# Laying out and multiplying a prompt's compression pairs one block earlier, on other engines

## The chip, the cores and the metric

The kernel runs on one core of a Trainium2 chip. The metric is the device time of one execution in microseconds, as the median of several runs. Times of single steps come from one profiled execution, and are counted from the start of its span.

## The reference, cut to what matters

The program is one step of a two-layer decoder for a prompt of 512 tokens and eight sampled tokens that share weights. In each layer, one projection feeds three branches: sparse attention, a short gated convolution A (3 taps) and a convolution C (31 taps). The attention's compressed branch needs compressed keys and values of the prompt:

```python
def compress_blocks(k, w1, b1, w2, b2, pe):
    ch = k.reshape(B, nch, CMP_STRIDE, G, D).transpose(0, 1, 3, 2, 4).reshape(B, nch, G, CMP_STRIDE * D)
    half = CMP_STRIDE * D
    h = (jnp.einsum('bngf,fh->bngh', ch[:, :-1], w1[:half])
         + jnp.einsum('bngf,fh->bngh', ch[:, 1:], w1[half:])
         + (pe.reshape(-1) @ w1 + b1))
    return jnp.einsum('bngh,hd->bngd', jax.nn.silu(h), w2) + b2
y_a, st_a = causal_dwconv(a_c * a_in, hist_a, lp['conv_a_w'])        # branch A: (a_b * y_a) @ w_a_out
y_c, st_c = causal_dwconv(c_val * jax.nn.sigmoid(c_gate), hist_c, lp['conv_c_w'])
```

With `CMP_STRIDE` 16 and 512 tokens there are 32 chunks; `D` is 64, and there are two groups `G` for the keys and two for the values.

## The kernel before, in words

Everything is written out by hand for five engines: TensorE, VectorE, ScalarE, GpSimd and SyncE, which issues the transfers. The work of a layer is cut into blocks. Each engine has its own list of instructions in a block, waits on semaphores within it, and all engines meet at the block's end. The tile `z` holds the input projection of all 520 tokens, transposed: 20 rows of tiles with 128 partitions each. The stretch of interest is three blocks that follow the projection, once per layer.

**Convolution block (line 808).** TensorE turns the six key and value tiles of `z` back into rows, in five row tiles of up to 128 tokens (line 841, and the gates on line 843); ScalarE copies each turn out of the matmul memory into `nat` (line 876), from which SyncE writes outputs (lines 822 to 825). Behind the five row tiles, TensorE turns the convolution states `st_a` and `st_c`, which SyncE loaded at the block's start (lines 811, 812), into `pn` (lines 849, 852); then it multiplies the position vectors `pe` with `w1` (line 859, "the position products") and turns the ends of both convolutions' inputs (lines 864, 865). ScalarE copies the position products to `cb` (line 887). VectorE makes the inputs `u_a` and `u_c`, waits for the turned states, copies them to `us_a` and `us_c` (lines 904 to 909), computes the taps of convolution A (lines 916, 918), multiplies the result into `oac` (line 919), fills `k_new` and `q_blk`, scales the queries (line 928) and `w2` (line 930), adds up `cbias` (lines 935, 936), and last copies the turned ends to `ends` (lines 938, 939). SyncE waits for these and issues four transfers of ends (lines 827 to 830). GpSimd has nothing to do.

**Compression block (line 972).** VectorE and ScalarE lay out the pairs: `side_by_side` (line 963) copies, for keys or values, even and odd tokens of each group of `z` side by side into `pairs`, four copies of 64x256 on each engine, read with stride. TensorE spreads the norm factor (line 978), waits for all eight copies, does the sixteen products of `w1` and `pairs` (line 983), and later the second products (lines 987, 988). VectorE and ScalarE cross over queries and keys between the two halves of the partitions in the meantime (`cross_over`, line 970, five copies on each), and VectorE copies the spread `factor` (line 1009). Behind the products come small steps: halves to `first` and `second` (lines 1014, 997), sums (1016, 1017), tanh (999), the product for the hidden values (1021), the second products, then `ck` on ScalarE (1001) and `cv` on VectorE (1023).

**Attention block (line 1067).** SyncE first loads two bias tables `toep_h` (line 1071), then more weights; TensorE scores, and works on gate products in between (line 1141).

Of the kernel before, what the change touches and what calls it, by code (L numbers as in the profile page):

```python
# [117 lines left out]
def build(nc, A, O):  # L118
# [5 lines left out]
    def sem(name):  # L124
        s = owner[-1].enter_context(nc.semaphore(name))
        sems.append(s)
        return s
# [31 lines left out]
    with stack:  # L159
# [624 lines left out]
        for L in range(DEPTH):  # L784
          with phase_semaphores():
# [11 lines left out]
            gate_n = sb(upto_b2, f"gate_n{L}", [P, QT, NG_W])  # L797
            with ExitStack() as scope:
# [8 lines left out]
                st_tr, end_tr, end_ready, outs = (sem(n) for n in ("st_tr", "end_tr", "end_ready", "outs"))  # L807
                with nc.Block() as block:
                    @block.sync
# [23 lines left out]
                    def _(e):  # L833
                        n = 0
                        for t in range(5):
                            w = P if t < 4 else NB
                            for q in range(2):
# [9 lines left out]
                        e.wait_ge(st_l, 32)  # L847
                        for c in range(2):
                            e.transpose(pn[:, 0, c * 16:(c + 1) * 16], st_a[:, c * P:(c + 1) * P], ident[0:16, 0:16])
                        for q in range(2):  # L850
                            for c in range(2):
                                mm = e.transpose(pn[:, 1, (2 * q + c) * 120:(2 * q + c + 1) * 120], st_c[:, q, c * P:(c + 1) * P], ident[0:120, 0:120])
                        mm.then_inc(st_tr, 1)

# [5 lines left out]
                        mm.then_inc(pem, 1)  # L860
                        e.wait_ge(ua_ready, 1)
# [7 lines left out]
                    def _(e):  # L869
# [18 lines left out]
                        mm.then_inc(cbs, 1)  # L888

                    @block.vector  # L890
                    def _(e):
# [27 lines left out]
                        link(e.tensor_tensor(oac[:, 4:6, :], y_a[:], z[:, Z_A + 2:Z_A + 4, :], ALU.mult))  # L919
                        link(e.tensor_copy(k_new[:, 0, :], z[:, Z_K + 2, SEQ:]))  # L920
# [16 lines left out]
                        e.wait_ge(end_tr, 1)  # L937
                        e.tensor_copy(ends[0:10, 0, :], pg[0:10, 0, 0, 0:256]).then_inc(end_ready, 1)
                        e.tensor_copy(ends[:, 1, :], pg[0:38, 0, 1, 0:256]).then_inc(end_ready, 1)
# [3 lines left out]
            with phase_semaphores(), ExitStack() as outer:  # L943
              with ExitStack() as scope:
                ck = sb(outer, "ck", [P, NCH])
                cv = sb(outer, "cv", [NCH, P])
                pairs = sb(scope, "pairs", [P, 8, 4, NCH])
# [3 lines left out]
                pr_used, comp, half2, pre, thd, hid = (sem(n) for n in (  # L951
                    "pr_used", "comp", "half2", "pre", "thd", "hid"))
# [3 lines left out]

                def side_by_side(e, kv):

                    for q in range(2):
                        for g in range(2):  # L960
                            src = z[g * HD:(g + 1) * HD, Z_K + kv, 0:SEQ].rearrange("p (n i q) -> p q i n", i=8, q=2)[:, q]
                            dst = pairs[q * HD:(q + 1) * HD, :, 2 * kv + g, :]
                            (e.copy(dst, src) if e is nc.scalar else e.tensor_copy(dst, src)).then_inc(pr_used, 1)
# [8 lines left out]
                with nc.Block() as block:  # L972
                    @block.tensor
                    def _(e):
# [5 lines left out]
                        e.wait_ge(pr_used, 8)  # L980
                        for kv in range(2):
                            for i in range(8):
                                mm = e.matmul(pg[:, 0, 0, kv * 64:(kv + 1) * 64], w1[:, kv, i, :], pairs[:, i, 2 * kv:2 * kv + 2, :],
                                              start=i == 0, stop=i == 7)
                        mm.then_inc(comp, 1)
# [5 lines left out]
                    def _(e):  # L991
                        side_by_side(e, 1)
# [3 lines left out]
                        for g in range(2):  # L996
                            e.copy(second[g * 64:(g + 1) * 64, :, 0:NCH], src[64:128, :, g, :]).then_inc(half2, 1)
# [1459 lines left out]
```

## Time and profile before

| | us |
|---|---|
| median of 3 runs (lowest, highest) | 3025.49 (3023.48, 3027.71) |
| the profiled execution | 3019.5 |
| its span, first to last instruction | 3017.7 |
| TensorE busy | 2709.6 (90%) |
| VectorE busy | 1536.0 (51%) |
| ScalarE busy | 891.9 (30%) |
| GpSimd busy | 273.8 (9%) |

The span is the time from the first to the last instruction of the profiled execution; the time of that execution is a little longer. A busy share is an average over all stages. For a change in one stage the timeline of that stage is read: which engine ends last in a block, and what it waited for. In the rows below PE is TensorE, DVE VectorE, ACT ScalarE, POOL GpSimd, and SPq SyncE's queue of transfers; L859 is line 859 of the kernel. One 32-bit matmul leaves two records.

### The profile page before, as it was taken

The numbers are of one execution on the slowest core, as the hardware profiler recorded it, in microseconds if no ns is written. First come the engines' busy times: TensorE is split into PE (matmuls) and PEld (weight loads), VectorE is DVE, ScalarE is ACT, GpSimd is POOL, SyncE is SP. The second block draws the span as 40 slices with busy tenths as digits, with TensorE's granted clock in tenths as the row PEclk, the third lists the DMA queues.
The fourth block names the chain that finished last, engine by engine and source line by source line (L and its number), as shares of the span: only waits on it lengthen the run. The fifth ranks groups of instructions, "written<-read, shape, count | busy, mean of one in ns | idle before, by whom it ended". The sixth has DMA issues, their size and how long they took to land. (4 is left out here: it accounts for less than half of the span.)

```text
span 3017.7 us, 49886 instructions
## 1 busy us (share of the span) xinstructions
PE 2709.6 (90%) x19400; PEld 2428.3 (80%) x19400; DVE 1536.0 (51%) x3298; ACT 891.9 (30%) x1971; POOL 273.8 (9%) x184
## 2 busy tenths in 40 slices
PE   5989989999899679999989799899988977799997
PEld 3977868877589569999979688778767976799997
DVE  4345657757454354553243466677574343554523
ACT  2123336630113142222221233466101223322221
POOL 1002310000003030000020022000000121200001
PEclk8988999988799789999989799899897988799998
DMA  6332236533343212333333322455243350233331
GB/s 176 96 124 71 75 98 181 182 118 85 85 133 125 92 57 78 90 94 91 92 79 91 112 79 75 152 174 185 67 97 101 107 180 24 62 91 92 89 97 53
DMA packets 486425, 312.85 MB, mean 104 GB/s; under 512 B 111732, under 2 KB 464312, under 8 KB 485664
## 3 DMA queue, kind: packets, MB, share of 16 engines
q1 hardware_dynamic: 449328, 299.70, 33.4%
q10 hardware_dynamic: 36864, 9.98, 1.4%
q8 instruction: 155, 2.54, 0.3%
q14 instruction: 78, 0.64, 0.1%
HBM read 290.37 MB, written 28.07 MB: 106 GB/s over the span
## 5 line engine op out<-in xcount | busy, mean ns | idle before, releaser
L341 PE MATMUL pg<-act_hi,w_lo 128*128 128x260 f32 x2304 | 481.2, 291 | 68.4 <-DVE act_lo L432 45.7
L341 PE MATMUL pg<-act_hi,w_hi 128*128 128x260 f32 x2304 | 474.3, 288 | 0.0
L341 PE MATMUL pg<-act_lo,w_hi 128*128 128x260 f32 x2304 | 473.5, 288 | 0.0
L303 DVE TENSOR_TENSOR w_lo<-w_raw,w_hi 128x1024 fp32r<-128x1024 f32 x218 | 268.5, 1232 | 396.7 <-ACT w_hi L295 396.7
L341 PEld LDWEIGHTS pg<-act_hi,w_lo 128*128 128x128 f32 x2304 | 365.5, 194 | 78.0 <-DVE w_lo L303 35.1
L341 PEld LDWEIGHTS pg<-act_hi,w_hi 128*128 128x128 f32 x2304 | 365.5, 194 | 0.0
L341 PEld LDWEIGHTS pg<-act_lo,w_hi 128*128 128x128 f32 x2304 | 365.1, 194 | 0.0
L295 ACT CAST w_hi<-w_raw 128x1024 fp32r<-128x1024 f32 x218 | 228.3, 1048 | 423.9 <-PE pg L341 349.2
L1392 DVE COPY pair<-pg 64x256 f32<-64x256 f32 x512 | 218.5, 427 | 103.6 <-PE pg L1487 60.0
L1487 PE MATMUL pg<-pair,w 128*128 128x256 f32 x1024 | 262.2, 380 | 0.0
L1392 ACT COPY pair<-pg 64x256 f32<-64x256 f32 x512 | 186.8, 365 | 150.1 <-PE pg L1469 87.4
L1487 PEld LDWEIGHTS pg<-pair,w 128*128 128x128 f32 x1024 | 175.8, 191 | 13.8
L1469 PE MATMUL pg<-ident,ring 128*128 128x128 f32 x1024 | 159.4, 281 | 27.1 <-DMA ring<-in_cache_kv 14.0
L1469 PEld LDWEIGHTS pg<-ident,ring 128*128 128x128 f32 x1024 | 123.8, 144 | 68.6 <-ACT pair L1392 28.7
L1141 PE MATMUL pg<-act_hi,w_lo 128*128 128x260 f32 x512 | 159.9, 312 | 0.0
L378 POOL TENSOR_TENSOR sq_hi<-sq_hi 128x520 f32<-128x520 f32 x48 | 70.0, 1459 | 860.5 <-ACT sq_hi L370 858.9
L1141 PE MATMUL pg<-act_lo,w_hi 128*128 128x260 f32 x512 | 146.7, 287 | 0.0
L1141 PE MATMUL pg<-act_hi,w_hi 128*128 128x260 f32 x512 | 146.6, 286 | 0.0
L341 PE MATMUL pg<-hid_hi,w_lo 128*128 128x260 f32 x704 | 142.1, 283 | 0.0
L341 PE MATMUL pg<-hid_hi,w_hi 128*128 128x260 f32 x704 | 141.5, 282 | 0.0
L341 PE MATMUL pg<-hid_lo,w_hi 128*128 128x260 f32 x704 | 141.5, 282 | 0.0
L1520 PE MATMUL pg<-act_f,w_raw 128*128 128x260 f32 x512 | 133.7, 421 | 3.3 <-DVE room L1860 2.6
(422 smaller groups left out, 4499.0 us busy)
## 6 DMA issues: line engine op xcount, KB each, us to landing
ring<-in_cache_kv SPq DMA_DIRECT2D x496, 128.0 KB, 2.3
w_raw<-in_w_ffn_in SPq DMA_DIRECT2D x88, 512.0 KB, 3.8
w_raw<-in_w_in SPq DMA_DIRECT2D x80, 512.0 KB, 4.1
cmem<-in_cache_mem SPq DMA_DIRECT2D x16, 1024.0 KB, 11.9
w_raw<-in_w_ffn_out SPq DMA_DIRECT2D x32, 512.0 KB, 3.7
gate_scratch<-z SPq DMA_DIRECT2D x32, 260.0 KB, 2.3
G<-gate_scratch SPq DMA_DIRECT2D x32, 260.0 KB, 5.2
win<-in_cache_win SPq DMA_DIRECT2D x16, 512.0 KB, 5.4
```

Source lines behind the costliest of these rows:

```text
L295: (e.copy(dst, src) if e is nc.scalar else e.tensor_copy(dst, src)).then_inc(whi_ready, 1)
L303: e.tensor_tensor(w_lo[:, n % 2, :], w_raw[:, v % RING, :], w_hi[:, n % 2, :].bitcast(F32), ALU.subtract).then_inc(w_ready, 1)
L341: mm = e.matmul(pg[:, ts, h, 0:wd], w[:, wk], x[:, k0 + k, at:at + wd], start=first and k == 0 and n == 0, stop=last and k == kn - 1 and n ...
L378: e.tensor_tensor(self.acc, self.acc, self.square_of(c), ALU.add).then_inc(sq_used, 2 if c == 1 else 1)
L1141: mm = e.matmul(pg[:, 1, h, 0:HALF], w[:, at_ % 2, k * P:(k + 1) * P], x[:, k, h * HALF:(h + 1) * HALF], start=k == 0 and m == 0, stop=k = ...
L1392: mm = copy(pair[q * HD:(q + 1) * HD, j % 2, :, g, 32 * r:32 * r + 32], src[:, q])
L1469: mm = e.transpose(pg[:, 0, m % 2, x * P:(x + 1) * P], ring[:, n % 2, 4 * r + x, kv * P:(kv + 1) * P], ident[:])
L1487: mm = e.matmul(pg[:, 1, n % 2, kv * 256:(kv + 1) * 256], w1[:, kv, 2 * r + i, :], pair[:, m // 4 % 2, 2 * r + i, :, :].rearrange("p g n - ...
L1520: mm = e.matmul(pg[:, 1, h, 0:HALF], w_raw[:, v % RING, k * P:(k + 1) * P], act_f[:, k, h * HALF:(h + 1) * HALF], start=k == 0, stop=k == ...
```

## The change

The pairs' buffer moves from the compression block to the convolution block, where GpSimd makes all eight copies, each waiting for the one before; TensorE does the sixteen products there, behind the position products and ahead of the turned ends. Product results now lie beside the position products in the matmul memory. TensorE turns the states ahead of the third row tile. GpSimd also does the product into `oac`, behind its copies and behind a semaphore of VectorE's first `k_new` copy. ScalarE copies the ends, behind `cb`. In the compression block, crossing over and the factor's copy move behind the small steps, and ScalarE waits for VectorE's clearing of `second`.

```diff
+            pairs = sb(upto_b2, f"pairs{L}", [P, 8, 4, SEQ // STRIDE])
...
+                def side_by_side(e, kv):
+                    for q in range(2):
+                        for g in range(2):
+                            if kv + q + g > 0:
+                                e.wait_ge(paired, 4 * kv + 2 * q + g)
+                            src = z[g * HD:(g + 1) * HD, Z_K + kv, 0:SEQ].rearrange("p (n i q) -> p q i n", i=8, q=2)[:, q]
+                            dst = pairs[q * HD:(q + 1) * HD, :, 2 * kv + g, :]
+                            e.tensor_copy(dst, src).then_inc(paired, 1)
+
                 with nc.Block() as block:
+                    @block.gpsimd
+                    def _(e):
+                        side_by_side(e, 0)
+                        side_by_side(e, 1)
+                        e.wait_ge(paired, 8)
+                        e.wait_ge(gated_a, 1)
+                        e.tensor_tensor(oac[:, 4:6, :], y_a[:], z[:, Z_A + 2:Z_A + 4, :], ALU.mult)
...
                         for t in range(5):
                             w = P if t < 4 else NB
+                            if t == 2:
+                                e.wait_ge(st_l, 32)
+                                for c in range(2):
+                                    e.transpose(pn[:, 0, c * 16:(c + 1) * 16], st_a[:, c * P:(c + 1) * P], ident[0:16, 0:16])
+                                for q in range(2):
+                                    for c in range(2):
+                                        mm = e.transpose(pn[:, 1, (2 * q + c) * 120:(2 * q + c + 1) * 120], st_c[:, q, c * P:(c + 1) * P], ident[0:120, 0:120])
+                                mm.then_inc(st_tr, 1)
...
-                        e.wait_ge(st_l, 32)
-                        for c in range(2):
-                            e.transpose(pn[:, 0, c * 16:(c + 1) * 16], st_a[:, c * P:(c + 1) * P], ident[0:16, 0:16])
...
                         mm.then_inc(pem, 1)
+                        e.wait_ge(paired, 8)
+                        for kv in range(2):
+                            for i in range(8):
+                                e.matmul(pg[:, 1, 1, kv * 64:(kv + 1) * 64], w1[:, kv, i, :], pairs[:, i, 2 * kv:2 * kv + 2, :],
+                                         start=i == 0, stop=i == 7)
                         e.wait_ge(ua_ready, 1)
...
                         mm.then_inc(cbs, 1)
+                        e.wait_ge(end_tr, 1)
+                        e.copy(ends[0:10, 0, :], pg[0:10, 0, 0, 0:256]).then_inc(end_ready, 1)
+                        e.copy(ends[:, 1, :], pg[0:38, 0, 1, 0:256]).then_inc(end_ready, 1)
...
-                        link(e.tensor_tensor(oac[:, 4:6, :], y_a[:], z[:, Z_A + 2:Z_A + 4, :], ALU.mult))
-                        link(e.tensor_copy(k_new[:, 0, :], z[:, Z_K + 2, SEQ:]))
+                        e.tensor_copy(k_new[:, 0, :], z[:, Z_K + 2, SEQ:]).then_inc(gated_a, 1)
...
-                        e.wait_ge(end_tr, 1)
-                        e.tensor_copy(ends[0:10, 0, :], pg[0:10, 0, 0, 0:256]).then_inc(end_ready, 1)
-                        e.tensor_copy(ends[:, 1, :], pg[0:38, 0, 1, 0:256]).then_inc(end_ready, 1)
...
                         mm.then_inc(rn_bc, 1)
-                        e.wait_ge(pr_used, 8)
-                        for kv in range(2):
-                            for i in range(8):
-                                mm = e.matmul(pg[:, 0, 0, kv * 64:(kv + 1) * 64], w1[:, kv, i, :], pairs[:, i, 2 * kv:2 * kv + 2, :],
-                                              start=i == 0, stop=i == 7)
-                        mm.then_inc(comp, 1)
                         e.wait_ge(hid, 1)
...
                     @block.scalar
                     def _(e):
-                        side_by_side(e, 1)
-                        cross_over(e, 1)
-                        e.wait_ge(comp, 1)
-                        src = pg[:, 0, 0, 0:128].rearrange("p (k g n) -> p k g n", k=2, g=2)
+                        src = pg[:, 1, 1, 0:128].rearrange("p (k g n) -> p k g n", k=2, g=2)
                         for g in range(2):
+                            if g == 0:
+                                e.wait_ge(cleared, 1)
...
                         e.activation(thp[:], first[:, :, 0:NCH], ACT.Tanh, scale=0.5).then_inc(thd, 1)
+                        cross_over(e, 1)
                         e.wait_ge(cmp2, 1)
...
-                        link(e.memset(second[:], 0.0))
-                        side_by_side(e, 0)
-                        e.wait_ge(rn_bc, 1)
-                        e.tensor_copy(S["factor"][:], N0.bc)
-                        cross_over(e, 0)
-                        e.wait_ge(comp, 1)
+                        e.memset(second[:], 0.0).then_inc(cleared, 1)
...
+                        cross_over(e, 0)
+                        e.wait_ge(rn_bc, 1)
+                        e.tensor_copy(S["factor"][:], N0.bc)
                         e.wait_ge(cmp2, 1)
```

## Rows read from the trace of the kernel before

**Rows 1.** Timeline (start, us), convolution block, first layer, VectorE and SyncE.

```profile
206.79 0.18 DVE L904 COPY us_a<-pn 128x16 f32<-128x16 f32 x1 [6.40 <-PE pn L852]
...
207.69 9.62 SPq L824 DMA_DIRECT2D out_kv_sample<-nat  x1
...
215.46 1.24 DVE L919 TENSOR_TENSOR oac<-y_a,z 128x1040 f32<-128x1040 f32 x1
...
220.30 0.40 DVE L939 COPY ends<-pg 38x256 f32<-38x256 f32 x1
220.73 0.24 SPq L827 DMA_DIRECT2D out_conv_a_prompt<-ends  x1
...
221.94 0.31 SPq L830 DMA_DIRECT2D out_conv_c_sample<-ends  x1
```

**Rows 2.** The same timeline, TensorE.

```profile
200.31 1.54 PE L841 MATMUL pa<-ident,z 128*128 128x128 f32 x6
...
205.27 0.39 PE L849 MATMUL pn<-ident,st_a 16*128 16x16 f32 x2
...
205.59 1.06 PE L852 MATMUL pn<-ident,st_c 120*128 120x120 f32 x4
...
206.44 6.84 PE L859 MATMUL pg<-vecs,w 128*128 128x2 f32 x32
...
213.73 0.42 PE L865 MATMUL pg<-ident,u_c 128*38 128x128 f32 x1
```

**Rows 3.** The same timeline, compression block, first layer.

```profile
222.83 0.11 DVE L1006 MEMSET second<- 128x66 f32 x1 [2.13 <-PEq L808]
...
225.09 0.70 DVE L1009 COPY factor<-pn 128x520 f32<-128x520 f32 x1 [0.52 <-PE pn L978]
225.35 2.69 ACT L970 COPY z<-z 64x512 f32<-64x512 f32 x5
...
225.38 7.09 PE L983 MATMUL pg<-pairs,w 128*128 128x64 f32 x32 [0.32 <-ACT pairs L963]
225.81 1.76 DVE L970 COPY z<-z 64x512 f32<-64x512 f32 x5
232.50 0.44 ACT L997 COPY second<-pg 64x64 f32<-64x64 f32 x2 [4.46 <-PE pg L983]
...
234.14 0.63 PE L987 MATMUL pa<-pairs,w 128*128 128x32 f32 x2 [1.67 <-DVE pairs L1021]
...
235.37 0.28 DVE L1023 TENSOR_TENSOR cv<-pa,b2row 32x128 f32<-32x128 f32 x1 [1.29 <-PE pa L988]
235.92 0.83 SPq L1071 DMA_DIRECT2D toep_h<-toep_scratch  x2
```

**Rows 4.** Windows, compression block, both layers: busy us by engine, clock, DMA.

```profile
222.75:235.92 13.17, 10.56 (x46) 9.79 (x46) 5.48 (x17) 6.15 (x13) 0.00 (x0) 0.50 0.15 55
...
1699.20:1712.36 13.16, 10.56 (x46) 9.78 (x46) 5.46 (x17) 6.15 (x13) 0.00 (x0) 0.50 0.14 50
```

**Rows 5.** Tile st_c: ns min/median/max, starts; landing in us.

```profile
L812 SPq DMA_DIRECT2D st_c<-in_state_conv_c x2: 424/442/459, 197.3 to 1673.5; - x2
...
DMA to landing us min/median/max: 2.8/2.9/3.0
```

**Rows 6.** Page, costliest groups: count, busy us, mean ns, idle before.

```profile
L1392 ACT COPY pair<-pg 64x256 f32<-64x256 f32 x512 | 186.8, 365 | 150.1 <-PE pg L1469 87.4
```

**Rows 7.** Groups of instructions on GpSimd, by form.

```profile
L303 POOL TENSOR_TENSOR w_lo<-w_raw,w_hi 128x1024 fp32r<-128x1024 f32 x30 | 71.5, 2384 | 2.4
...
L295 POOL CAST w_hi<-w_raw 128x1024 fp32r<-128x1024 f32 x30 | 31.1, 1037 | 565.8 <-POOLq L972 317.6 <-PE pg L1141 248.2
```

**Rows 8.** Timeline, cross-attention block, GpSimd's strided copy and VectorE beside it.

```profile
1042.27 1.22 DVE L2240 TENSOR_TENSOR px<-px,dnx 128x1024 f32<-128x1024 f32 x1
1042.51 1.09 POOL L2195 COPY pxT<-qx 128x32 f32<-128x32 f32 x1
```

**Rows 9.** The same view, 2 us of the second layer's attention block.

```profile
1716.00:1718.00 2.00, 2.00 (x15) 1.95 (x13) 0.00 (x0) 1.16 (x6) 0.00 (x0) 0.77 0.90 246
```

More of the change, by code:

```diff
@@ L807, in build @@
                 st_tr, end_tr, end_ready, outs = (sem(n) for n in ("st_tr", "end_tr", "end_ready", "outs"))
-                with nc.Block() as block:
+                paired, gated_a = sem("paired"), sem("gated_a")
+                def side_by_side(e, kv):
[6 more added lines that the diff above has]
+                            e.tensor_copy(dst, src).then_inc(paired, 1)
+                with nc.Block() as block:
+                    @block.gpsimd
[5 more added lines that the diff above has]
+                        e.tensor_tensor(oac[:, 4:6, :], y_a[:], z[:, Z_A + 2:Z_A + 4, :], ALU.mult)
                     @block.sync
@@ L845, in _ @@
                                 n += 1
-                        e.wait_ge(st_l, 32)
-                        for c in range(2):
-                            e.transpose(pn[:, 0, c * 16:(c + 1) * 16], st_a[:, c * P:(c + 1) * P], ident[0:16, 0:16])
[L850 to L853, printed above, removed]
                         e.wait_ge(w1l, 64)
@@ L946, in build @@
                 cv = sb(outer, "cv", [NCH, P])
-                pairs = sb(scope, "pairs", [P, 8, 4, NCH])
                 first = sb(scope, "first", [P, 2, NCH + 1])
@@ L950, in build @@
                 thp = sb(scope, "thp", [P, 2, NCH])
-                pr_used, comp, half2, pre, thd, hid = (sem(n) for n in (
-                    "pr_used", "comp", "half2", "pre", "thd", "hid"))
+                cleared, half2, pre, thd, hid = (sem(n) for n in (
+                    "cleared", "half2", "pre", "thd", "hid"))
                 cmp2, ck_ready, cv_ready = (sem(n) for n in ("cmp2", "ck_ready", "cv_ready"))
@@ L955, in build @@
                 N0 = S["norm0"]
[L957 to L963, printed above, removed]
                 def cross_over(e, g):
@@ L1005, in _ @@
                         link = lambda i: dve_chain(e, i)
-                        link(e.memset(second[:], 0.0))
-                        side_by_side(e, 0)
-                        e.wait_ge(rn_bc, 1)
-                        e.tensor_copy(S["factor"][:], N0.bc)
-                        cross_over(e, 0)
-                        e.wait_ge(comp, 1)
-                        src = pg[:, 0, 0, 0:128].rearrange("p (k g n) -> p k g n", k=2, g=2)
+                        e.memset(second[:], 0.0).then_inc(cleared, 1)
+                        src = pg[:, 1, 1, 0:128].rearrange("p (k g n) -> p k g n", k=2, g=2)
                         for g in range(2):
```

## The prediction, made before the changed kernel was run

> **What bounds the kernel now.** The busy table of the page says little here: TensorE is busy over most of the span, but the change touches two short blocks of each layer, so I went to the timeline of just those blocks, the convolution block and the compression block behind it. A block ends when its last engine is done, and none starts the next one earlier; so the question in each is which engine comes last.
>
> In the convolution block of the first layer two engines work one after the other. VectorE has to wait for the turned states and starts its long chain at 206.79; at 220.70 it ends with the two copies of the ends, and only then SyncE issues its last four transfers, the last of them from 221.94 to 222.25 [rows 1]. That is the last work of the block; the next block starts 0.50 later, at 222.75. TensorE is done long before: its last turn ends at 214.15 [rows 2]. So VectorE's chain, then SyncE's issues, set this block's end, and TensorE idles for 8 us at its end.
>
> In the compression block it is the other way round. The sixteen products of the pairs (32 records) take 225.38 to 232.47 on TensorE, and VectorE and ScalarE, both done with crossing over by 228.04, wait for them; then a short chain of small steps runs to 235.65 [rows 3]. The block takes 13.17 us in the first layer and 13.16 in the second [rows 4], so I work out the first and count it twice.
>
> **Convolution block, step by step.** (1) The states are turned ahead of the third row tile. Before, their six turns run from 205.27 to 206.65; the third tile's turns begin at 200.31 [rows 2]. The new turns run 200.31 to 201.69, if the states have landed: the second transfer is issued at 197.3 and lands a median 2.9 later, 200.2 [rows 5], so there is a cover of 0.1 us only, and if it fails the loss is that wait. VectorE starts at 201.83, the same 0.14 behind them as now, instead of 206.79: 4.96 earlier. Behind the six turns on TensorE's queue stand the turns of tiles three to five; they, ScalarE's copies of them and the first output transfer come 1.38 later. TensorE's next products then start where they did, since it does the same work in another order: 206.44, end 213.28 [rows 2]. SyncE's stuck issue (9.62 us at 207.69) is over at 217.31 [rows 1]; even 1.38 later, and with one short issue behind it, that is ahead of the ends.
>
> (2) VectorE loses the product into oac, 1.24, and the two copies [rows 1]. Its chain, without counting the copies, ends by 220.70 - 4.96 - 1.24 = 214.50 (cbias, near its end, waits for the copies of the position products, which stay where they are, a little behind 213.28).
>
> (3) TensorE gains the pairs' products behind the position products: 213.28 + 7.09 = 220.37, at the duration they have now [rows 3]. The ends are queued behind them: from 213.28 to 214.15 now [rows 2], 0.87, so 221.24.
>
> (4) ScalarE copies the ends: the trace has no such copy on it; between 0.22 (a 64x64 copy from the same memory, two in 0.44 [rows 3]) and 0.40 (VectorE's own [rows 1]); I take 0.365, the ScalarE copy of 256 columns from that memory [rows 6]. Two of them and a start of 0.03: 222.00. SyncE's four issues take 220.73 to 222.25 now, 1.52 [rows 1]: 223.55. **The block ends 1.30 later than now.** What was VectorE's end is now TensorE's: the late thing has changed owner.
>
> (5) GpSimd lays out the pairs: eight copies of 64x256 with strided reading, from about 197, where the block starts, each behind the last. TensorE asks for them at 213.28, so eight copies are hidden up to 2.04 us each. No row shows this copy on GpSimd. From below, its one-input cast takes 1037 ns for 1024 columns [rows 7], so 0.26 for 256; from above, the only strided copy on it takes 1.09 us for 32 elements [rows 8], which as a price per element would be 8.7 us. I take 0.60, the two-input rate of 2384 ns per 1024 [rows 7] on 256, because that copy of 32 elements was waiting and not working: it ended at 1043.60, 0.11 after VectorE's two-input operation that started before it ended at 1043.49 [rows 8]. Eight times 0.60 end at 202 alone, and at 211.7 if each waits out a VectorE operation as long as the product into oac (1.24) as well: still hidden. The product into oac costs GpSimd 2.42 (2384 ns for 1040 columns instead of 1024), from 210.7 on, behind VectorE's y_a: cost nothing, because TensorE's path runs to 221. The added wait on VectorE's first k_new copy stands only in GpSimd's queue, with nothing behind it.
>
> **Compression block.** TensorE starts it with the spread of the norm factor, done by 225.09, when VectorE's copy of it starts now [rows 3]. VectorE's clearing of the small buffer, for which ScalarE now waits, is over at 222.94 [rows 3]. From 222.97 on, the small chain that now takes 232.50 to 234.14 (1.64) [rows 3] reaches the second products at 224.61; these wait for the spread to 225.1 and end near 226.3. That is not the end any more: VectorE crosses over from 224.57 (1.76), copies the factor (0.70) and adds the row (0.28) [rows 3]: 227.4 with the starts. ScalarE crosses over behind its tanh, from about 224.3 (2.69) [rows 3], and finishes ck, an operation like VectorE's row, at about 227.3. So the last work ends at 227.4 where it ended at 235.65: **8.3 us less**. The pair copies and the 7.09 of products are out of the block; the crossing is the new bound.
>
> Sum: 8.3 - 1.3 = 7.0 per layer, 14.0 for two. The profiled execution took 3019.5 (span 3017.7), 6.0 below the median of the three runs; on it the sum gives 3005.5, on the median 3025.5 - 14.0 = **3011.5 us**. About 0.2% (6.0 us) is what a measurement of this kernel can tell from no change.
>
> Behind the blocks I cost nothing. The next block's first transfer is issued at 235.92 [rows 3], and would be at about 229.0, nearer to the outputs, which come 1.4 later than now. Transfers fill 0.15 of the compression block's 13.17 us [rows 4], 2.0 in all; if all of that stood in front of the first bias table, VectorE's first step would be 2.0 late, at worst 4.0 for two layers (3015.5). I take nothing, because TensorE has gate products to work on there that do not need the table.
>
> **The rivals.** *GpSimd and VectorE hold each other up.* GpSimd's copy in [rows 8] stood still until VectorE's operation was over. If the reverse holds too, each GpSimd instruction puts its length into VectorE's chain: at 0.60, 214.50 + 8 x 0.60 + 2.42 = 221.7, still ahead of 223.55. From 0.83 each VectorE ends the block. At 1.09, the whole length of that row, it ends at 225.6, 2.1 later per layer: gain 4.9 per layer, **3015.7**; from 1.32 each the gain is under 0.2%. Against: VectorE has a wait for the states in which GpSimd can work, and some of its operations read the matmul memory and not the common one. The Trainium skill, "SBUF — State Buffer", section "Who interferes with whom", says that a GpSimd instruction that reads SBUF and a VectorE one with two SBUF inputs exclude each other for the whole instruction, whichever comes second standing still. By that rule this rival's stall is real and only its length is open; the trace agrees with one half of it, the 0.11 us above.
>
> *GpSimd's strided copy is as slow as the row says at face value* (the other side). TensorE waits in front of the products: with 8 copies of x from 197, the gain is gone at 197 + 8x = 213.3 + 7.0, x = 2.9 us. At 8.7 us the pairs are done at 266.6, TensorE is 53.3 late, and each layer loses 46.3: **3118**. For it: there is no clean row of a strided copy. Against: the 0.11 us above, and 0.60 is far from 2.9.
>
> *The clock comes up earlier.* The compression block runs at a granted clock of 0.50 (1.2 GHz) in both layers [rows 4], and the clock is up in the block after only from about 1716.9 in the second layer (0.77 over 1716 to 1718 [rows 9]), 4.5 us into it. With the products right behind the position products TensorE works 14 us without a pause. If that brings the higher level (2.4 GHz) by the next block, half of 4.5 is saved per layer: **3007.0**. Against: 10.56 busy us of 13.17 in the compression block did not raise it [rows 4].
>
> **Chances.** Forecast 0.78; holding up 0.10 (0.06 faster, 0.04 within 0.2%); slow copy 0.07 (0.06 slower, 0.01 within, where x lies near 2.9); clock 0.05. A forecast cut short by several small delays, 0.02, counts as no change. Faster 0.87, same 0.07, slower 0.06. The range goes from the clock case (less a us for the run) to the lock case with copies near 1.3 us: 3006 to 3019.
>
> **What would show it.** Right: VectorE's us_a copies some 5 us earlier; the products starting directly behind the position products, with no wait on GpSimd; compression block near 4.9 us instead of 13.2, its last work the cv row or ck; convolution block 1.3 longer, ended by SyncE behind ScalarE's ends. Wrong: GpSimd copies over 0.8 us with VectorE operations lengthened (first rival), or a TensorE wait on pairs before the products (second); a clock over 0.5 in these blocks (third); or states that land after 201.

## The result, and the profile after

The changed kernel took 2999.57 us (median of three runs, 2999.54 to 3006.7) against 3025.49 before: a ratio of 0.9925, 95% interval 0.9904 to 0.9945. That is 25.9 us faster where 14.0 were forecast, and below the stated range. Two further comparisons gave 0.9952 (0.9938 to 0.9966) and 0.9927 (0.9912 to 0.9942), by the medians 15.8 and 21.0 us. Single executions of either kernel scatter by 10 to 14 us, so the steps are judged by the two blocks in the traces: from the issue of the first state transfer to that of the first bias table.

| trace | two blocks, first layer | second layer | position products | rest of the span |
|---|---|---|---|---|
| before | 39.02 | 39.29 | 6.84, 6.84 | 2939.4 |
| changed | 29.25 | 29.69 | 4.61, 3.89 | 2938.8 |

The blocks account for 9.77 + 9.60 = 19.4 us, against 14.0 in the forecast. So 2.7 per layer are missing in the sum, and all of them are in the convolution block. Its timeline in the first layer of the changed kernel (start us, duration, engine, line, operation; the block starts at 201.78):

```profile
201.80 7.53 POOL L818 COPY pairs<-z 64x256 f32<-64x256 f32 x8 [119.90 <-POOLq L782]
...
203.45 1.67 DVE L925 SCALAR_TENSOR_TENSOR u_c<-thc,z 128x1040 f32<-128x1040 f32 x1
...
205.31 1.06 PE L863 MATMUL pn<-ident,st_c 120*128 120x120 f32 x4
...
206.51 0.18 DVE L932 COPY us_a<-pn 128x16 f32<-128x16 f32 x1 [0.36 <-PE pn L863]
...
210.38 4.61 PE L879 MATMUL pg<-vecs,w 128*128 128x2 f32 x32
...
213.07 9.48 SPq L844 DMA_DIRECT2D out_kv_sample<-nat  x1
...
214.85 7.07 PE L884 MATMUL pg<-pairs,w 128*128 128x64 f32 x32
...
216.51 2.41 POOL L827 TENSOR_TENSOR oac<-y_a,z 128x1040 f32<-128x1040 f32 x1 [7.19 <-DVE k_new L947]
...
216.66 2.53 DVE L952 TENSOR_SCALAR q_blk<-z 64x32 f32<-64x32 f32 x2
...
221.19 0.16 DVE L963 TENSOR_TENSOR cbias<-cbias,vecs 128x2 f32<-128x2 f32 x1
...
222.59 1.46 SPq L845 DMA_DIRECT2D out_win_sample<-nat  x1
...
223.08 0.36 ACT L916 COPY ends<-pg 38x256 f32<-38x256 f32 x1
224.09 0.28 SPq L847 DMA_DIRECT2D out_conv_a_prompt<-ends  x1
...
225.29 0.42 SPq L850 DMA_DIRECT2D out_conv_c_sample<-ends  x1
```

The forecast had the block end 1.30 later than [rows 1]. It ended 1.42 earlier: SyncE's last issue stood at 25.35 us into the block before, and stands at 225.71 - 201.78 = 23.93 now. VectorE's us_a copies start 4.7 into the block instead of 9.9, as forecast. The products of the pairs take 7.07, as forecast, with no wait on GpSimd. The position products are what the forecast did not have: 4.61 instead of the 6.84 of [rows 2], and they start 8.60 into the block instead of 9.54. The windows over that stretch show why (us, then busy us of TensorE, its weight loads, VectorE, ScalarE and GpSimd, the granted clock, and transfers):

```profile
208.00:209.00 1.00, 1.00 (x5) 1.00 (x6) 0.90 (x4) 0.37 (x2) 0.91 (x2) 0.50 0.15 65
209.00:210.00 1.00, 0.93 (x7) 0.45 (x6) 0.93 (x3) 0.93 (x3) 0.32 (x1) 0.80 0.15 65
210.00:211.00 1.00, 1.00 (x12) 0.82 (x9) 0.90 (x4) 0.78 (x4) 0.00 (x0) 1.00 1.07 458
212.00:213.00 1.00, 1.00 (x11) 1.00 (x10) 0.96 (x2) 0.03 (x1) 0.00 (x0) 0.91 1.24 523
213.00:214.00 1.00, 1.00 (x7) 1.00 (x6) 0.93 (x3) 0.00 (x0) 0.00 (x0) 0.50 0.50 190
```

The granted clock goes from 0.50 to 1.00 and back. Before, it was 0.50 from 1.1 us into the convolution block of the first layer, and from its start in the second, to the end of both blocks. The first 4 us of its position products in both layers:

```profile
206.50:210.50 4.00, 4.00 (x21) 4.00 (x20) 3.29 (x13) 0.15 (x1) 0.00 (x0) 0.50 0.98 402
1682.90:1686.90 4.00, 4.00 (x21) 4.00 (x21) 3.33 (x13) 0.11 (x1) 0.00 (x0) 0.50 0.99 404
```

And one more line of the timeline matters: SyncE's last issue of the row outputs runs from 222.59 to 224.05, while ScalarE was done with the ends at 223.44. With TensorE faster, SyncE, stuck since 213.07, is the last engine.

The compression block came out as forecast, 4.83 us instead of 13.17 ([rows 4] before, forecast 4.9). In its timeline the second products on TensorE are early, and VectorE's and ScalarE's crossing over (line 985) is followed directly by the last two steps:

```profile
226.24 2.28 PE L993 MATMUL pn<-ident,norm_r 128*128 128x128 f32 x10 [3.47 <-PEq L820]
...
227.78 2.69 ACT L985 COPY z<-z 64x512 f32<-64x512 f32 x5
...
228.05 1.76 DVE L985 COPY z<-z 64x512 f32<-64x512 f32 x5
...
230.44 0.27 DVE L1030 TENSOR_TENSOR cv<-pa,b2row 32x128 f32<-32x128 f32 x1
230.49 0.29 ACT L1010 ACTIVATE ck<-pa,vecs 128x32 f32<-128x32 f32 x1
231.03 0.84 SPq L1078 DMA_DIRECT2D toep_h<-toep_scratch  x2
```

### The profile page after: what moved, and what is told of

Same layout as the page of the kernel before. It is cut to its first block and busy times, and to the rows that moved or that the text cites. A ratio compares the mean times of both kernels' runs of the same rounds, so it can differ in the third digit from the quotient of the medians.

```text
span 2997.8 us, 49888 instructions
## 1 busy us (share of the span) xinstructions
PE 2700.5 (90%) x19400; PEld 2421.5 (81%) x19400; DVE 1536.2 (51%) x3284; ACT 888.1 (30%) x1967; POOL 292.8 (10%) x202
```

## The experiments

All times are device times beside runs of the kernel before on the same chip; block times come from each run's trace.

### Does the picture repeat?

The kernel before, unchanged:

> The kernel before once more, unchanged, to see what of a trace repeats. If the extra gain lies in the two blocks: convolution and compression block together take 39.0 us (first layer) and 39.3 (second) again, with the granted clock at 0.50 throughout and the position products at 6.84, while the rest of the span moves by some us. If the extra gain is only scatter of single executions: the two blocks themselves differ from 39.0 and 39.3 by more than 1 us.

The blocks took 39.00 and 39.12 with the clock at 0.50 and position products of 6.83 and 6.84; the rest of the span was 2942.1 instead of 2939.4. The blocks repeat to 0.2 us, the rest does not. The changed kernel, unchanged:

> The changed kernel once more. Theory: the two blocks take 29.3 and 29.7 again, the granted clock is up for some 3.4 us during the position products in both layers, these take 4.5 and 3.9 instead of 6.84; the ratio of times is 0.992 to 0.9935, for 39.0 + 39.3 - 29.3 - 29.7 = 19.4 us is 0.0064. Rival (the clock came up there by luck of one execution): position products at 6.84 in one layer or both, and the two blocks near 32.

The blocks took 28.64 and 29.35, the position products 4.46 and 3.78, with the clock up in both layers. The blocks and the clock came as expected. The ratio did not: it was 0.9952 (0.9938 to 0.9966), a smaller gain than the 0.992 to 0.9935 that the blocks promised, from six runs between 2995.4 and 3009.7, against 17 of the kernel before between 3015.5 and 3025.2. The luck-of-one-execution rival is out. What the rest of the span does is taken up below.

### What brings the clock up?

The changed kernel with the states turned behind the fifth tile again:

```diff
-                            if t == 2:
-                                e.wait_ge(st_l, 32)
...
+                        e.wait_ge(st_l, 32)
+                        for c in range(2):
+                            e.transpose(pn[:, 0, c * 16:(c + 1) * 16], st_a[:, c * P:(c + 1) * P], ident[0:16, 0:16])
...
                         e.wait_ge(w1l, 64)
```

> The changed kernel with the states turned behind the fifth row tile again, all else as changed. Theory (the state turns ahead of the third tile are what brings the clock up): granted clock 0.50 throughout, position products 6.84, the products of the pairs start 16.4 us into the block instead of 13.1, the two blocks take some 32.0 per layer, 2.5 to 2.8 more than the changed kernel, so about 5 us more in all. Rival 1 (VectorE's earlier start is the extra gain): position products stay below 5 and the two blocks take 34 or more, VectorE last. Rival 2 (the earlier turns are worth nothing): 29.3 and 29.7 as before.

The position products took 6.84 in both layers, with the clock down. First the timeline, then the first 4 us of the position products in both layers as windows (columns as above):

```profile
210.29 6.84 PE L879 MATMUL pg<-vecs,w 128*128 128x2 f32 x32
```

```profile
210.30:214.30 4.00, 4.00 (x21) 4.00 (x20) 3.26 (x12) 0.20 (x1) 0.00 (x0) 0.50 0.67 269
1677.80:1681.80 4.00, 4.00 (x21) 4.00 (x20) 3.29 (x13) 0.15 (x1) 0.00 (x0) 0.50 0.98 403
```

The two blocks took 31.23 and 31.65, 2.0 more per layer than in the first trace of the changed kernel, 2.3 to 2.6 more than in the second; the ratio was 0.9964 (0.9951 to 0.9976). So the place of the turns is worth 2.0 to 2.6 per layer, and VectorE's start, here 4.8 later, is worth little: its chain ended at 23.4 into the block, ahead of ScalarE's ends at 24.5. The rest of the change, without the turns' place, gives 7.8 and 7.6 per layer.

The other way round, the kernel before with only the turns moved:

```diff
                         for t in range(5):
                             w = P if t < 4 else NB
+                            if t == 2:
+                                e.wait_ge(st_l, 32)
...
-                        e.wait_ge(st_l, 32)
-                        for c in range(2):
...
```

> The kernel before with the states turned ahead of the third tile, nothing else. Theory: the clock comes up, position products 4 to 4.7; VectorE's chain ends 5 us earlier, at 18.8 into the block, but SyncE, stuck in the issue of the sampled key rows until 20.4 and in the next until 22, ends the block at about 23.5 instead of 25.35: gain 1.9 per layer, 3.7 in all. Rival 1 (VectorE's start alone sets the end, as in the prediction's first step): gain 5.0 per layer, 10 in all. Rival 2 (the clock has another cause): position products 6.84.

The windows over the position products show the clock up in both layers, and they took 4.76 and 3.79:

```profile
208.50:212.50 4.00, 4.00 (x32) 4.00 (x30) 3.71 (x9) 1.65 (x3) 0.00 (x0) 0.78 0.48 195
1678.20:1682.20 4.00, 4.00 (x36) 3.91 (x36) 3.75 (x8) 1.65 (x5) 0.00 (x0) 0.93 0.82 337
```

VectorE's chain ended 5.1 earlier, but the block only 2.0 and 1.7. SyncE's timeline says why: stuck until 220.16 and with one more issue until 221.68, it reaches the ends' issues, whose data were there at 218.56.

```profile
211.22 8.94 SPq L824 DMA_DIRECT2D out_kv_sample<-nat  x1
220.21 1.47 SPq L825 DMA_DIRECT2D out_win_sample<-nat  x1
221.72 0.31 SPq L827 DMA_DIRECT2D out_conv_a_prompt<-ends  x1
...
222.77 0.45 SPq L830 DMA_DIRECT2D out_conv_c_sample<-ends  x1
```

So step 1 alone, which the forecast priced through VectorE, gains 2.00 and 1.75 per layer. And the total did not show even that: ratio 1.0002 (0.9990 to 1.0015), though the two profiled executions of this comparison, 3018.6 here and 3022.0 of the kernel before, differ as the blocks do. In all three versions measured beside these runs of the kernel before, the medians gain 4.5 to 5.9 us less than the blocks (15.8 where the blocks give 20.3, 9.9 for 15.4, -2.1 for 3.8). Why is open.

One thing that moves the rest of the span can be seen in this trace. The attention stage, from the first bias table to the first load of window rows, took 387.4 in the second layer instead of 382.3, and 383.1 in the first instead of 385.4. Windows in the second layer's attention block, first of this kernel (the block starts at 1706.4), then of the kernel before (from 1712.4):

```profile
1714.00:1718.00 4.00, 2.04 (x7) 1.22 (x8) 2.05 (x14) 1.79 (x8) 0.00 (x0) 0.75 0.01 2
1718.00:1722.00 4.00, 4.00 (x20) 3.30 (x17) 2.83 (x14) 1.91 (x7) 0.00 (x0) 0.50 0.00 0
1722.00:1726.00 4.00, 4.00 (x19) 3.56 (x18) 0.58 (x2) 0.00 (x1) 0.16 (x1) 0.50 0.00 0
```

```profile
1720.00:1724.00 4.00, 2.79 (x20) 2.28 (x21) 2.54 (x15) 1.79 (x8) 0.00 (x0) 1.00 0.02 5
1724.00:1728.00 4.00, 4.00 (x31) 2.99 (x30) 2.53 (x11) 2.44 (x9) 1.06 (x2) 1.00 0.00 0
1728.00:1732.00 4.00, 3.65 (x31) 2.90 (x29) 3.36 (x14) 1.58 (x5) 2.36 (x1) 1.00 0.01 4
```

In the first the clock, once up, falls back to 0.50 and stays there for 8 us and more; in the second it stays at 1.00. Over all traces the stage takes 381.9 to 383.1 us where the clock stays up after its first rise, and 385.0 to 387.9 where it falls back (leaving out the version that changes this block). In the five traces of the kernel before and of the changed kernel it fell back in the first layer and never in the second; here it is the other way round. So 2 to 6 us a layer go with this, in a block that no step of the change touches. What decides it stays open.

Is it TensorE's own stream, or VectorE's earlier chain? In the kernel before, the six turns were done twice, the first time with nobody waiting for them:

```diff
+                            if t == 2:
+                                e.wait_ge(st_l, 32)
...
+                                        mm = e.transpose(pn[:, 1, (2 * q + c) * 120:(2 * q + c + 1) * 120], st_c[:, q, c * P:(c + 1) * P], ident[0:120, 0:120])
```

> The kernel before with the six state turns done twice: ahead of the third tile with nobody waiting for them, and at their old place for VectorE. Theory (TensorE's own unbroken work brings the clock up): clock over 0.50 during the position products, these under 5 us, although VectorE still starts us_a at 10 to 11 us into the block; two blocks 39 to 40, no gain. Rival (VectorE's earlier chain has to do with it): position products 6.84.

```profile
211.40:215.40 4.00, 4.00 (x29) 4.00 (x27) 3.32 (x13) 0.83 (x1) 0.00 (x0) 0.70 0.86 353
1684.90:1688.90 4.00, 4.00 (x21) 4.00 (x20) 3.27 (x12) 0.18 (x1) 0.00 (x0) 0.50 0.98 401
```

In the first layer the clock came up (0.70 over these 4 us; position products 5.36, a little more than expected) with VectorE starting as late as before; in the second it stayed down (6.84). The two blocks took 38.65 and 39.85, so there was next to no gain, as expected. So VectorE's chain isn't needed for it, and the turns do not bring it up every time. In the eleven traces with turns ahead of the third tile the clock came up in 19 of 22 layers; in the three traces without, in 0 of 6. Two of the three exceptions have a wait in front of the turns: the states landed late and TensorE stood still for 0.59 and 0.15 us (the first layer of the next experiment, the second of the one with sixteen copies). But waits of up to 0.25 occur where it came up too, and the third has none. Why these three stayed down is open, and so is what in the new order of the turns brings the clock up.

### What are GpSimd's two jobs worth?

The product into oac back on VectorE:

```diff
-                        e.wait_ge(paired, 8)
-                        e.wait_ge(gated_a, 1)
-                        e.tensor_tensor(oac[:, 4:6, :], y_a[:], z[:, Z_A + 2:Z_A + 4, :], ALU.mult)
...
-                        e.tensor_copy(k_new[:, 0, :], z[:, Z_K + 2, SEQ:]).then_inc(gated_a, 1)
+                        link(e.tensor_tensor(oac[:, 4:6, :], y_a[:], z[:, Z_A + 2:Z_A + 4, :], ALU.mult))
+                        link(e.tensor_copy(k_new[:, 0, :], z[:, Z_K + 2, SEQ:]))
```

> The changed kernel with the product into oac back on VectorE; GpSimd only lays out the pairs. Theory (VectorE is not the end of the block): the two q_blk steps take 0.4 together again instead of 2.5, VectorE's chain ends at 18.7 instead of 19.6 although it has the 1.24 back, and the two blocks take 28.6 to 29.7 as in the changed kernel. Rival (taking the product off VectorE was part of the gain): two blocks 1.2 longer per layer.

The two q_blk steps are where the engines meet. Their group (ns: shortest, median, longest), first in the changed kernel, then here:

```profile
L952 DVE TENSOR_SCALAR q_blk<-z x4: 194/1249/2305, 216.7 to 1681.1; 64x32 f32<-64x32 f32 x4
```

```profile
L950 DVE TENSOR_SCALAR q_blk<-z x4: 189/192/194, 217.4 to 1684.6; 64x32 f32<-64x32 f32 x4
```

With the product on GpSimd (216.51 to 218.92) one 64x32 step of VectorE takes 2.3 us instead of 0.19, and the pair of them ends at 219.19, 0.27 behind it; without it none is long. VectorE's chain ended at 18.9 instead of 19.6 although it had the product back, so this move gains VectorE nothing. In the second layer the two blocks took 29.55 (29.69 in the changed kernel): VectorE is not the end. In the first they took 31.41, because there the clock stayed down, as the windows over the position products show:

```profile
210.70:214.70 4.00, 4.00 (x21) 4.00 (x20) 3.72 (x9) 1.47 (x3) 0.00 (x0) 0.50 0.69 286
1677.50:1681.50 4.00, 4.00 (x36) 4.00 (x35) 3.71 (x9) 1.64 (x5) 0.00 (x0) 0.93 0.78 322
```

That layer is a useful accident: states third, as forecast, but without the clock, and with the product back on VectorE, which does not end the block. It gains 39.02 - 31.41 = 7.6 us, where the forecast had 7.0.

The pairs laid out twice, sixteen copies each behind the last:

```diff
-                        side_by_side(e, 0)
-                        side_by_side(e, 1)
-                        e.wait_ge(paired, 8)
+                        for again in range(2):
+                            for kv in range(2):
+                                side_by_side(e, kv, again)
+                        e.wait_ge(paired, 16)
```

> The changed kernel with GpSimd laying out the pairs twice, sixteen copies instead of eight, each behind the last. Theory (the copies are hidden until TensorE asks for them at about 13.0, and each takes 0.62, up to 1.5 where VectorE holds it up): sixteen end at 13 to 15 into the block, TensorE waits 0 to 2 us, SyncE's end at 23.3 to 24.4 hides most of it, two blocks at most 1 us longer per layer; VectorE's taps get longer where they meet a copy. Rival (the copies are already on the path through VectorE or TensorE): two blocks longer by a second set's whole 7.5 us.

The copies' group in the changed kernel (ns), and GpSimd's sixteen in the first layer here (start, us):

```profile
L818 POOL COPY pairs<-z x16: 606/621/1533, 201.8 to 1670.8; 64x256 f32<-64x256 f32 x16
```

```profile
198.36 13.39 POOL L818 COPY pairs<-z 64x256 f32<-64x256 f32 x16 [118.42 <-POOLq L782]
```

A copy takes 0.62, and 1.53 where VectorE holds it up. Sixteen end at 13.4 into the block, and the products start at 13.47, 0.1 behind the position products; the two blocks took 29.40 in the first layer (29.25). So a whole second set was hidden. VectorE's chain paid: it ended at 21.8 instead of 19.6. The second layer took 31.59, again with the clock down.

### What ends the convolution block now?

The transfer of the old window rows left out (4088 KB a layer; those rows of one output are not written):

```diff
-                        e.dma_start(o_layer("win_sample")[:, :, 0:WINDOW - 1].rearrange("o b w k g d -> (o b) w (k g d)"),
-                                    A["cache_win"][L:L + 1][:, :, 1:WINDOW].rearrange("o b w k g d -> (o b) w (k g d)")).then_inc(outs, 16)
```

> The changed kernel without the transfer of the old window rows (4088 KB a layer, left out, so those rows of one output are not written). Theory (SyncE, stuck behind that transfer, now ends the convolution block): the issue of the sampled key rows takes under 1 us instead of 9.5 to 10.2, the last issue ends about 1.7 us behind ScalarE's copies of the ends, 23.2 us into the block, and the compression block starts at 23.8 in both layers, where it started at 23.9 to 25.0; VectorE's first step of the attention block comes 2.9 behind the first issue, as in the kernel before, and not 3.6 to 5.2. Rival (ScalarE's ends were the end all along, as the prediction has it): compression block at 24.5 and 25.0 as in the changed kernel.

SyncE's timeline in the first layer:

```profile
213.09 1.01 SPq L842 DMA_DIRECT2D out_kv_sample<-nat  x1
214.15 1.19 SPq L843 DMA_DIRECT2D out_win_sample<-nat  x1
223.93 0.24 SPq L845 DMA_DIRECT2D out_conv_a_prompt<-ends  x1
...
224.90 0.30 SPq L848 DMA_DIRECT2D out_conv_c_sample<-ends  x1
```

The issue that stuck for 9.48 takes 1.01. In the second layer the compression block starts 23.35 into the stretch instead of 24.96, 1.6 less, where the theory had 1.2. Of this 1.0 is SyncE's delay (in the changed kernel it was free at 22.4 in that layer, with the ends ready at 21.5), and 0.6 is that the four issues of ends took 1.3 instead of 1.9. In the first layer the states landed late, the position products took 5.1, the ends were copied by 22.5 instead of 21.7, and the next block starts at 24.35 (24.51): there the later ends took up what SyncE gave, and the layer does not tell theory from rival. VectorE's first step of the attention block came 2.8 and 3.2 behind the first issue, against 5.2 and 3.5 in the changed kernel.

So the stuck issue can be taken out of the way without leaving work out. The six small output issues were moved behind the bias tables and the first two weight loads:

```diff
-                        e.dma_start(o_layer("kv_sample").rearrange("o b i k g d -> (o b i) (k g d)"), nat[0:NB, 4, 0:512]).then_inc(outs, 16)
-                        e.dma_start(o_layer("win_sample")[:, :, WINDOW - 1:WINDOW].rearrange("o b w k g d -> (o b w) (k g d)"), nat[0:NB, 4, 512:768]).then_inc(outs, 16)
-                        e.wait_ge(end_ready, 2)
-                        e.dma_start(o_layer("conv_a_prompt").rearrange("o i t d -> (o i t) d"), ends[0:2, 0, :]).then_inc(outs, 16)
...
                         load_units(e, vg + RING, vg + RING + 2)
+                        o_layer = lambda n: O[n][L:L + 1]
+                        e.dma_start(o_layer("kv_sample").rearrange("o b i k g d -> (o b i) (k g d)"), nat[0:NB, 4, 0:512]).then_inc(outs, 16)
...
```

> The changed kernel with SyncE's last six small issues (sampled key rows, last window row, the four ends) moved into the attention block, behind the bias tables and the first two weight units. Theory: the convolution block ends with ScalarE's copies of the ends at 21.5 and the compression block starts at 22.1; the two blocks take 26.8 per layer instead of 28.6 to 29.7, 4 to 5 us less in all, and the attention block is no longer than before. Rival (given back): the bias tables come out later behind the window transfer, VectorE's first step of the attention block comes 7 us behind the first issue, and the attention stage is longer by what the block lost.

ScalarE's timeline, its second copy of the ends and its first step in the compression block:

```profile
221.20 0.36 ACT L909 COPY ends<-pg 38x256 f32<-38x256 f32 x1
222.05 0.44 ACT L998 COPY second<-pg 64x64 f32<-64x64 f32 x2 [0.50 <-DVE second L1008]
```

ScalarE's first step in the next block follows 0.49 behind the copies. The two blocks took 26.85 and 26.57, as expected, the attention stages 382.7 and 385.0 (in the second the clock fell back). The ratio was 0.9918 (0.9901 to 0.9935). VectorE's first step in the attention block came 4.9 behind the first issue (2.9 before); with a stage of 382.7 in that layer, nothing was paid for it.

Then crossing over moved into the convolution block, in ScalarE's and VectorE's idle time there:

```diff
                         mm.then_inc(cbs, 1)
+                        e.wait_ge(scaled, 1)
+                        cross_over(e, 1)
                         e.wait_ge(end_tr, 1)
...
                         link(e.tensor_tensor(cbias[:], cbias[:], vecs[:, V_B1:V_B1 + 2], ALU.add))
+                        cross_over(e, 0)
...
-                        cross_over(e, 1)
                         e.wait_ge(cmp2, 1)
```

> Late outputs as in e5_late_outs, and the crossing over moved into the convolution block: ScalarE's five copies behind cb, where it idles from 13.7 to 21, VectorE's behind cbias, with the scaling of the queries moved ahead of the taps. Theory: ScalarE's copies are hidden, VectorE's end at 21.4, the ends still close the block at 21.5, and the compression block shrinks from 4.7 to about 4.0, where the spread of the norm factor and the second products are the bound: two blocks 26.0 per layer. Rival (VectorE becomes the end of the convolution block): the crossing's 1.8 is added there and the two blocks take 27 to 28.

The two blocks took 26.26 and 25.90, of it the compression block 3.9, as expected; the median was 2994.77, ratio 0.9907 (0.9891 to 0.9923). And the second score between the gate products:

```diff
                         score(0)
-                        for j in range(EACH):
-                            gate(j)
+                        gate(0)
                         score(1)
+                        gate(1)
```

> Late outputs as in e5_late_outs, and in the attention block the second score between the first two quarters of gate products instead of behind them. Theory: TensorE's idle time in front of the first probabilities' turn, 2.3 us from about 6.5 to 8.8 in every trace, shrinks below 1.5, the granted clock falls back less often behind it, and the attention stage takes 382 in both layers; time 0 to 5 us under e5_late_outs. Rival: the second score now waits for the bias table, which lands 4.5 to 5 behind its issue, TensorE idles there instead and the stage is no shorter.

In the first layer TensorE's idle time shrank to 0.7 us and the stage took 381.2. In the second TensorE stood still for 1.0 in front of the score, behind VectorE's first step and so behind the bias table, as the rival has it, and the stage took 384.1. The clock did not fall back in either, but in the second it rose only 10.2 us into the block, against 3.9 in the first. The two blocks took 27.58 and 26.80. Median 2993.36, ratio 0.9903 (0.9886 to 0.9920). The changed kernel beside these two on the same chip:

> The changed kernel a third time, beside the versions made from it. Its times so far lie in two groups, near 3000 and near 3009. Theory (the clock decides): the two blocks take 28.6 to 29.7 if the clock comes up in them and 31 if it does not, and the attention stage 382 or 385 to 387, by whether the clock falls back in it; an execution near 3009 shows two or more of the longer values. Rival (something else sets the groups, such as transfers): an execution near 3009 with the short values in all four places.

3001.92, ratio 0.9927 (0.9912 to 0.9942). Both versions lie below it, by 7.2 and 8.6 us in the median; their intervals against the kernel before overlap with its own by the ends, so which is faster by how much is better taken from the blocks (26.1 on average with crossing over moved, against 29.4). On the groups the theory did not hold as stated: the traced execution took 3005.74 with the short values in three of the four places (29.19, 29.63, and 382.0 in the second attention stage; 386.9 in the first). Its rest of the span was 2945.1, against 2935.6 in the execution of 2995.39; only 1.6 of these 9.5 us lie in the two attention stages. So the scatter is spread over other stages too, and this study did not follow it there.

## Why the prediction was wrong

The direction and most of the working held. By its own steps:

- **Step 1, the states.** VectorE started 4.7 to 5.1 into the block (forecast 4.9). The cover of 0.1 for the states' landing was as thin as said: TensorE waited between 0 and 0.6 us in the traces. The sentence that failed is "TensorE's next products then start where they did, since it does the same work in another order: 206.44, end 213.28". The same work in another order ran at another clock: they started 0.4 to 0.9 earlier and took 4.61 and 3.89 instead of 6.84. Shown by the runs with only the turns moved back (6.84) and only the turns moved (4.76, 3.79).
- **Step 1, SyncE.** "Ahead of the ends" was right for a block that ends at 26.7 into it (with the clock down, the ends came at 24.5 and 25.0 and SyncE was free at 22.2), and wrong for the one that came: the stuck issue and the one behind it end at 22.3 (first layer), and the ends were ready at 21.7. The one behind it takes 1.46 in that layer, and the forecast put no price on it. In the six traced layers of the changed kernel SyncE came 0.3 to 1.1 behind the ends in five and 0.2 ahead of them in one. The run without the window transfer shows it for one layer, 1.0 of the 1.6 there.
- **Step 2, VectorE.** Forecast to end by 17.6 into the block, measured 19.6. GpSimd's product held up q_blk by 2.1, and its copies held up three small VectorE copies (0.60, 0.49 and 0.42 instead of 0.17 each) by 1.0; against that, the 17.6 still had the two copies of the ends in it, 0.8. The first rival's sum had 24.8 at 0.60 a copy, as if every GpSimd instruction were added whole. The delay was hidden, as that sum said too.
- **Steps 3 and 4.** Products 7.07 (7.09 forecast), ends 0.36 each on ScalarE (0.365).
- **Step 5, GpSimd.** 0.62 a copy (0.60), eight in 7.53 us; the product 2.41 (2.42). That the 1.09 us of [rows 8] for 32 elements was mostly wait and not work fits: 256 elements read with stride take 0.62.
- **Compression block.** 4.83 (4.9), ended by cv and ck behind crossing over, as forecast.
- **Behind the blocks.** VectorE's first step of the attention block came 5.20 and 3.54 behind the first issue of a bias table, 2.92 and 2.80 before: 2.3 and 0.7 late, where up to 2.0 was named and nothing taken. The stages took 386.5 and 381.9 (385.4 and 382.3 before), which is inside what the clock there does by itself, so a price cannot be told.

So without the clock the sum is off by 0.6 to 0.7 per layer (7.6 and 7.7 measured in two layers with states third and the clock down, the second with the doubled copies; 7.0 forecast). Most of that is the convolution block, which ended 0.75 later in the first of these layers instead of 1.30. With the clock up, 9.6 to 10.4 per layer. The third rival named the clock, but in the wrong place and with too small a chance: it looked for a rise in time for the next block, from the products of the pairs, and argued from the compression block that these do not raise it. That argument held, they ran at 0.50. What it left unasked was whether the moved turns would change the clock ahead of them.

The clock does not make up the whole miss. By the blocks alone the time would have been 3025.5 - 19.4 = 3006.1, just inside the range. The other 6.5 of the 25.9 us lie outside the blocks, and no step of the change accounts for them. Part of it lies in the time that the gain is taken from: the three runs of the kernel before had a median 6.0 above its profiled execution (3019.5) and 2.6 to 4.9 above its medians in the later comparisons (3020.6 to 3022.9). The two profiled executions differ by 20.0. The repeats, 15.8 and 21.0, lie on both sides of what the blocks give (19.4 to 20.3). So that the time fell so far below the range is in part chance.

The first rival's mechanism is real and hidden. In the first layer the three long copies of GpSimd (1.53, 1.51 and 0.98) each ended 0.47 to 0.49 behind the VectorE operation that was running when they started. In the other direction, the q_blk step of 2.3 ended with GpSimd's product, and the run without that product takes it away. The Trainium skill, "SBUF — State Buffer", section "Who interferes with whom", says that the engine that comes second stands still for the other's whole instruction; these rows agree. For a VectorE operation with one input, as the q_blk step is, the section limits this to a mode that uses two ports; no row here shows the mode. The second rival, a slow strided copy, is out: a copy takes 0.62, and a doubled set was hidden.

## What to carry to other kernels

A stretch that runs at the lower clock is not a fixed price: when work is put in front of it on TensorE, ask whether the clock it gets there changes, and give both prices. Once a block's last engine is made faster, look for the next one by what each engine's queue still holds, the transfer queue's issues included, each with its duration. Where single executions scatter by more than the effect, compare the stretch itself in several traces.

## What the runs showed of the hardware that was not expected

Six small turns on TensorE (1.4 us), put between others, brought the granted clock up for some 3 us in 19 of 22 layers; without them it came up in 0 of 6. In the attention block the clock, after its first rise, falls back in some executions and not in others, at 2 to 6 us of the stage each time. And a transfer issue of 16 KB held SyncE's queue for 8.6 to 10.9 us behind a transfer of 4 MB, and for 1.0 without it.
